# A transformer block on eight cores: weight units in DRAM as two blocks of 4096-byte rows instead of one of 8192-byte rows

### What is the reference?

```python
D_MODEL, SEQ, D_FF = 2048, 512, 8192          # 16 heads of 128: 6 dilated, 4 differential, 6 stick-breaking
h = rmsnorm(x, g_attn[l])
proj = h @ w_in[l]                             # 2048 x 6144
...
mixed = jnp.concatenate([out_a, out_b, out_c], axis=-1)    # shapes left out
x = x + mixed @ w_out[l]                       # 2048 x 2048
h = rmsnorm(x, g_mlp[l])
x = x + jnp.square(jax.nn.relu(h @ w_mlp_in[l])) @ w_mlp_out[l]   # 2048 x 8192, 8192 x 2048
return rmsnorm(x, g_final)
```

### Which lines change?

The host lays every unit out as two blocks of 128 rows of 4096 bytes, the columns 0 to 1023 of all partitions and then the columns 1024 to 2047. The transfer of a unit walks both blocks, with the same destination as before; the two half transfers of the first and the last unit now read one block each. Semaphores, order and number of transfers are unchanged.

```diff
--- before.py
+++ after.py
@@ -542,15 +542,16 @@
 
                     for part in range(2):
                         cols = slice(1024 * part, 1024 * part + 1024)
-                        sp.dma_start(raw_of(0)[:, cols], wqb[0][:, cols]).then_inc(s_first[part], 16)
+                        sp.dma_start(raw_of(0)[:, cols], wqb[0][part]).then_inc(s_first[part], 16)
                     continue
                 if u == len(UNITS) - 1:
 
                     for part in range(2):
                         cols = slice(1024 * part, 1024 * part + 1024)
-                        sp.dma_start(raw_of(u)[:, cols], w_down[i][:, cols]).then_inc(s_last[part], 16)
+                        sp.dma_start(raw_of(u)[:, cols], w_down[i][part]).then_inc(s_last[part], 16)
                     continue
-                sp.dma_start(raw_of(u), SOURCE[kind][i % 4 if kind in ("xt", "xk") else i - 4 if kind == "wk" else i])\
+                unit = SOURCE[kind][i % 4 if kind in ("xt", "xk") else i - 4 if kind == "wk" else i]
+                sp.dma_start(raw_of(u).rearrange("p (h c) -> p h c", h=2), unit.rearrange("h p c -> p h c"))\
                     .then_inc(s_raw[SLOT[u]], 16)
                 if u == 24:
                     sp.dma_start(given[:, :], smalls).then_inc(s_small, 16)
@@ -1612,6 +1613,10 @@
     def lay(a):
         return np.ascontiguousarray(a)
 
+    def halves_apart(a):
+
+        return lay(a.reshape(a.shape[0], P, 2, 1024).swapaxes(1, 2))
+
     x, w_in, w_out, w_up, w_down = (np.asarray(a)[0] for a in (x, w_in, w_out, w_mlp_in, w_mlp_out))
 
     first, parts = 0, [[], [], []]
@@ -1655,6 +1660,8 @@
         "g_attn": lay(np.asarray(g_attn)[0].reshape(NK, P).T),
         "g_final": lay(np.asarray(g_final)),
     }
+    for name in ("wqb", "wqac", "xb", "wk", "wv", "wo", "w_up", "w_down", "x_t", "x_k"):
+        shared[name] = halves_apart(shared[name])
     given = [np.asarray(g_mlp)[0].reshape(NK, P).T, np.asarray(diff_subln_g)[0].reshape(P, 1)]
     lams = [np.broadcast_to(np.asarray(v)[0], (P, 64)) for v in (diff_lam_q1, diff_lam_k1, diff_lam_q2, diff_lam_k2)]
```

### Where does the old version spend its time?

The page is one execution under the profiler, slowest core; times in us unless marked ns, Lnnn a source line. Parts: engine busy times, 40 slices in busy tenths (PEclk is TensorE's granted clock), DMA queues, the critical chain, the costliest instruction groups (busy, mean ns, idle before and its releaser), DMA issues.

```text
span 737.6 us, 8983 instructions; the slowest of 8 cores (729.3 to 737.6 us)
## 1 busy us (share of the span) xinstructions
PE 634.5 (86%) x3300; PEld 491.7 (67%) x3300; DVE 575.7 (78%) x643; ACT 513.2 (70%) x671; POOL 4.9 (1%) x13
## 2 busy tenths in 40 slices
PE   4799999999999999898579999977787878777775
PEld 2598899999989989755467666544444544444442
DVE  3698944747568888898789999977787778778776
ACT  4587735646586877886579999766667766666674
POOL 0000010000000000000000000000000000000000
PEclk9799999999999999999789999999999999999999
DMA  8999999994995797999999999999999999999981
GB/s 251 337 335 332 332 269 323 323 326 136 320 335 182 248 322 243 334 331 342 345 336 341 335 340 339 337 344 330 343 343 342 334 343 337 343 340 332 343 247 35
DMA packets 32827, 227.70 MB, mean 309 GB/s; under 512 B 3744, under 2 KB 3872, under 8 KB 5712
## 3 DMA queue, kind: packets, MB, share of 16 engines
q1 hardware_dynamic: 31792, 225.10, 91.3%
q10 hardware_dynamic: 992, 2.03, 1.3%
HBM read 226.53 MB, written 0.58 MB: 308 GB/s over the span
## 4 chain that ended last, share of the span: by engine, by line
PE 39%; DMA 35%; DVE 21%; ACT 3%; issue 2%; SPq 0%; ACTq 0%; DVEq 0%
PE bank L1242 38%; DMA raw<-w_down 19%; DMA raw<-w_up 9%; DVE w_parts_and_own L915 9%; DVE x_parts L915 6%; DMA work<-w_down 4%; DVE softplus_and_probs L915 3%; DMA raw<-wqb 2%; ACT w_parts_and_own L600 1%; DVE carried_ring L1106 1%; DVE work L1186 0%; PE bank L1348 0%; ACT x_parts L600 0%; DVE hidden L1196 0%; DVE work L943 0%
## 5 line engine op out<-in xcount | busy, mean ns | idle before, releaser
L915 DVE TENSOR_TENSOR w_parts_and_own<-raw,w_parts_and_own 128x1024 fp32r<-128x1024 f32 x149 | 178.2, 1219 | 40.6 <-ACT w_parts_and_own L600 40.2
L600 ACT ACTIVATE w_parts_and_own<-raw 128x1024 fp32r<-128x1024 f32 x149 | 152.4, 1052 | 49.5 <-DMA raw<-w_up 18.3
L1242 PE MATMUL bank<-w_parts_and_own 128*128 128x512 f32 x452 | 132.4, 430 | 28.3 <-DVE w_parts_and_own L915 28.1
L1242 PEld LDWEIGHTS bank<-w_parts_and_own 128*128 128x128 f32 x452 | 83.2, 199 | 70.1 <-DVE w_parts_and_own L915 49.3
L1242 PE MATMUL bank<-w_parts_and_own,hidden 128*128 128x512 f32 x252 | 73.7, 423 | 22.7 <-DVE w_parts_and_own L915 18.1
L915 DVE TENSOR_TENSOR x_parts<-raw,x_parts 128x1024 fp32r<-128x1024 f32 (+1 forms) x69 | 77.5, 1127 | 15.0 <-ACT x_parts L600 14.1
L1242 PE MATMUL bank<-carried_ring,x_parts 128*128 128x384 f32 (+4 forms) x480 | 82.0, 318 | 0.7 <-issue 0.6
L1242 PEld LDWEIGHTS bank<-carried_ring,x_parts 128*128 128x128 f32 x480 | 75.1, 192 | 4.5 <-issue 0.9
L1242 PEld LDWEIGHTS bank<-w_parts_and_own,hidden 128*128 128x128 f32 x252 | 44.1, 192 | 49.4 <-DVE w_parts_and_own L915 37.9
L600 ACT ACTIVATE x_parts<-raw 128x1024 fp32r<-128x1024 f32 (+1 forms) x69 | 67.2, 978 | 10.1 <-DMA raw<-w_up 5.9
L1242 PE MATMUL bank<-x_parts,w_parts_and_own 128*128 128x512 f32 x212 | 63.1, 424 | 12.0 <-DVE x_parts L915 10.5
(11 more groups left out here) (184 smaller groups left out, 874.9 us busy)
## 6 DMA issues: line engine op xcount, KB each, us to landing
raw<-w_up SPq DMA_DIRECT2D x34, 1024.0 KB, 33.7
raw<-w_down SPq DMA_DIRECT2D x33, 1024.0 KB, 32.3
work<-w_up SPq DMA_DIRECT2D x17, 1024.0 KB, 33.3
work<-w_down SPq DMA_DIRECT2D x17, 1024.0 KB, 33.0
raw<-wqac SPq DMA_DIRECT2D x12, 1024.0 KB, 19.2
raw<-wk SPq DMA_DIRECT2D x10, 1024.0 KB, 18.2
raw<-wv SPq DMA_DIRECT2D x10, 1024.0 KB, 10.5
raw<-wo SPq DMA_DIRECT2D x9, 1024.0 KB, 12.7
```

The lines of the kernel that those rows point to most:

```text
L600: nc.scalar.activation(split_cols(half, parts[:, 0, :]), split_cols(half, raw_half(half)), ACT.Copy)\
L915: nc.vector.tensor_tensor(split_cols(half, parts[:, 1, :]), split_cols(half, src), split_cols(half, parts[:, 0, :]).bitcast(F32), ALU.subt ...
L1242: return nc.tensor.matmul(o, a, b, start=start, stop=True, skip_group_check=True)
```

### How long did it take before?

| | us |
|---|---|
| time, median of 3 runs | 753.68 (752.74 to 757.39) |
| the profiled execution: span of its slowest core | 737.6 (all cores 729.3 to 737.6) |
| TensorE, VectorE, ScalarE busy on that core | 634.5, 575.7, 513.2 |
| bytes moved on that core, mean rate | 227.70 MB, 309 GB/s |

### What was expected?

It took weight transfers to bound the kernel from 316 us, plainly from 472 us. At 350 instead of 339 GB/s 402 us become 389, at most 13 us saved, 8 to 9 counted: 745 us, range 734 to 762.

### What happened to the run time?

Run time went up by 1.1%.

| | before | changed |
|---|---|---|
| time, median of 5 runs each, one chip | 755.14 us (752.74 to 757.39) | 763.61 us (761.3 to 765.22) |
| changed over before | | 1.0107, 95% interval 1.0078 to 1.0135 |
| span of the slowest core in the profiled execution | 737.6 us | 760.8 us |

What follows compares the result with a forecast made beforehand.

Steps and rivals of the forecast that it cites:

- The step that failed: Stretch bound by transfers: engines not at a fixed ceiling, shorter rows could lift 339 to 350 GB/s, at most 13 us.
- the 8 to 9 us to be won: Gain counted out of at most 13 us, part being lost up to 472 us where VectorE is close to its limit.
- Where the change acts: From 316 us DMA engines nearly always busy, from 472 us only transfers in the chain; before 316 us little changes.
- The other support of the step that failed: Skill's about 702 GB/s for two cores loading together in 4 KiB rows, against 678 for two cores here.
- The rival: Fixed DMA time per row: 12 ns for each of 8 more rows, 3.19 us a megabyte, 766 us; slower, chance 0.18.
- No limit by issue: Issue cost is no limit: some eleven units lie queued ahead, 34 us over 3.09 us each.
- Memory: The memory behind the DMA engines has a say in the rate; shorter rows spread over it could gain.

### Why was the prediction wrong?

The prediction was 745 us from 754, faster by 1.1%; the kernel became slower by 1.1% (1.0107, and 1.0131 on another chip). The main cause: a row costs its DMA engine some time beside its bytes, about 9 ns in the median packet (309 ns for 8192 bytes, 159 for 4096, 84 for 2048). So twice the rows cut the rate of the stretch in which the kernel waits mostly for weights from 340.5 to 333.2 GB/s, and the 130 megabytes that are read there took 8.8 us longer.

The step that failed: the prediction said that the rate isn't at a fixed ceiling, since one stretch of 3 us had 350 GB/s with the engines as busy, and that shorter rows could lift 339 to 350. That stretch shows no such room. At 350 GB/s it holds 128 packets of 8192 bytes, and at 340 it would hold some 124; the same stretch with 1 us more has 338 GB/s, in the kernel before, core 1:

```profile
700.00:704.00 4.00, 3.23 (x12) 1.85 (x12) 3.26 (x3) 2.38 (x3) 0.00 (x0) 1.00 0.98 338
```

The changed kernel, at 332 GB/s over 220 us on one core, has a stretch of 4 us at 355 there. The level is that of the long stretch, and with rows of 4096 bytes it fell to 333 to 334. So the 8 to 9 us to be won became 9 us lost.

The other steps, and what else that one rested on:

- Where the change acts. The prediction said that from 316 us on, and plainly from 472 us, the DMA engines set the end, and that before 316 us little changes. That was right (but for a detail: from the landing of the last unit to the end of the span it is 20 us in the kernel before, not 19): with only the units of the output projection and the MLP in two blocks the whole loss was there (1.016), and with only those of the attention stages in two blocks there was none (0.9989). The first MLP unit was issued between 305 and 309 us in both kernels on cores without the clock of 0.81.
- The other support of the step that failed. The Trainium skill, "DMA: Bandwidth & Descriptors", section "SWDGE vs HWDGE vs iDMA", gives about 702 GB/s for two cores loading in rows of 4 KiB, with nothing else running. Here, with all eight cores loading, two cores with such rows had 2 times 333, 666 GB/s, and with rows of 8 KiB 2 times 340. The prediction set a rate measured elsewhere at one row size beside a rate of this kernel at another, and no row of this case stood between the two; the measurement decides.
- The rival. The prediction's way to the slower side, at a chance of 0.18, was a fixed cost of each row, with 12 ns for each of 8 more rows, 3.19 us for a megabyte, 766 us. The mechanism is the one that acted. Its size was too large: 9 ns in the median packets and 5.5 to 8.4 ns in the rates, 3.14 to 3.15 us for a megabyte.
- No limit by issue. It said that the units lie queued far enough ahead. Right: the queue shrank from eleven units to seven, and the kernel before, held to seven ahead, kept its 338 to 340 GB/s.
- Memory. The prediction hoped that rows spread over the memory would gain. Putting the two rows of a partition side by side again, still as 4096-byte rows, left 333 GB/s. So the distance between them had no part in it, neither way.

The profiled spans, 737.6 and 760.8 us, exaggerate the change: in the second, six cores had a granted clock of 0.81 of 2.4 GHz between 80 and 165 us and ended 13 to 25 us after the other two, whose spans were 740.0 and 735.7 us.

### What carries over to other kernels?

When a stretch waits for DMA alone with share 1.00, count the rows: here each cost 9 ns in the median packet and 5.5 to 8.4 ns in the rates. With some 400 us of such a stretch, going from 8192 to 4096 bytes took 1.3% of the kernel, and going to 2048 bytes 6%. Of the three lengths the longest, a whole partition of the destination, was the fastest. Don't read a rate that the hardware could reach from a few microseconds of a trace; take it from the whole stretch, or compare the durations of single packets at two sizes.

### What did the runs show of the hardware?

- The median packet took 309, 159 and 84 ns for 8192, 4096 and 2048 bytes, the same on all cores: 27.3 GB/s for the bytes and 9 ns for the row. The waits on top (mean 75, 36 and 17 ns) went nearly with the bytes and not with the rows, so they hide little of the fixed cost: by the means a row costs 6 to 7 ns.
- The queue held fewer units with more rows: 34, 23 and 17 us from issue to landing at 8, 16 and 32 rows per engine. At rows of 8192 bytes a queue held to seven units (21 us) cost nothing; one of five was run only with rows of 2048 bytes, where it can't be told apart from the rows.
- A granted clock of 0.81 of 2.4 GHz came on some cores from about 40 to 200 us, with TensorE busy nearly all of that time. The changed kernel had it on six cores in one profiled execution and on none in another, on another chip. Where it came on six and on four cores, these ended 20 and 24 us after the others on average.
- A lower clock slowed no transfers where the DMA set the pace: between 316 and 480 us core 7 of the changed kernel had 0.82 with 333 GB/s in one execution and 0.94 with 332 GB/s in another, at a DMA share of 0.99 and 1.00.
